# Hybrid attention / ConvFFN trunk on 8 cores: transfers of 128 rows, the heads' outputs and new states interleaved with the state products, shorter norms

### What is the reference?

```
trunk(x):
    for layer i in (0, 1):
        h = rmsnorm(x)
        layer 0: q, k, v, r, gd = h @ w_in            # gated linear attention, 4 heads, keys 128, values 256
                 g = log_sigmoid(gd @ w_gate_up + b) / 16
                 S_new = exp(sum g) * S + sum k_dec^T v;   o = q exp(cumsum g) S + (masked q k^T decay) v
                 x += (rmsnorm_per_head(o) * gain * silu(r)) @ w_out
        layer 1: b, c, u = h @ w_in;  x += (b * conv3(c * u)) @ w_out
        z = rmsnorm(x) @ w_up                          # 1024 -> 2 * 2816
        x += (silu(gate) * up of conv3(z) + bias) @ w_down
    return rmsnorm(x), states, conv caches
```

### What was edited?

- The earlier rows come as four transfers of 128 rows (the last 23 zero) and not two of 105; the later copy of `x` as 128 rows (92, then the rest) and not 92, and ahead of unit 13, with the state, which is in two tiles of its own so that it can land early. The result is stored as 128 rows.
- In the state products' last quarter, the outputs of heads 0 and 1 are formed ahead of it and those of heads 2 and 3 behind it; norm, gate and transpose of `og` go by halves between new-state and projection products.
- The products for the new states are copied from PSUM by ScalarE, and VectorE adds the decayed old states during the first FFN; their store moves to the ninth chunk.
- The first norm uses ScalarE's root and one refinement instead of the shift and three; row norms take `(r * r) * m` in one operation with `m` already times -0.5, and start on the first half's sum.
- The squared norms `rbc2` come from ScalarE, heads are gated in the order 1, 0, 2, 3, and the first products of a phase wait for the low half of the weights only ahead of the products that need it.

```diff
@@ -354,9 +367,8 @@
             x_columns(j)
         load_unit(1)
         sp.dma_start(x[:, :], x_in).then_inc(sem["x_in_done"], 16)
-        for half in range(2):
-            sp.dma_start(before[0:PR, 2 * half:2 * half + 2, :],
-                         before_in[half]).then_inc(before_here[half], 16)
+        for t in range(PT):
+            sp.dma_start(before[:, t, :], before_in[t]).then_inc(before_here[t], 16)
         load_unit(2)
         sp.dma_start(reset[:, :], reset_in).then_inc(sem["reset_done"], 16)
         load_unit(3)
@@ -364,13 +376,14 @@
         sp.dma_start(mask_words[:, :], mask_in).then_inc(sem["mask_in_done"], 16)
         for u in range(4, UNITS):
             load_unit(u)
-            if u == UO + 1:
-                sp.wait_ge(sem["g_full"], KT)
-                sp.dma_start(s0[:, :, :], s0_in).then_inc(sem["s0_done"], 16)
+            if u == UO:
                 sp.wait_ge(sem["ss_done"], 1)
-                sp.dma_start(x[0:R, :], x_later_in).then_inc(sem["x_in_done"], 16)
-            if u == WIDE + MORE:
+                sp.dma_start(x[:, :], x_later_in).then_inc(sem["x_in_done"], 16)
+                sp.wait_ge(sem["v_full"], 2)
+                sp.dma_start(s0_first[:, :, :], s0_in[:, 0:3, :]).then_inc(sem["s0_done"], 16)
+                sp.dma_start(s0_last[:, :], s0_in[:, 3, :]).then_inc(sem["s0_done"], 16)
+            if u == STATE_OUT:
                 sp.wait_ge(sem["snew_done"], 2)
                 sp.dma_start(state_out, snew[:, :, :, :]).then_inc(sem["state_saved"], 16)
             if u == MIX.end:
...
@@ -413,16 +426,22 @@
             s, hs = slot(u), hi_slot(u)
             pe.wait_ge(sem["hi_done"], NTH[u] + 1)
-            pe.wait_ge(sem["lo_done"], NTH[u] + 1)
             pe.wait_ge(sem["xh_done"], half)
             for out, hi, lo, blk, cut, first, last in products:
                 pe.matmul(out, hi, wh[:, hs, blk, cut], start=first, stop=False, skip_group_check=True)
-                pe.matmul(out, hi, wl[s][:, blk, cut], start=False, stop=False, skip_group_check=True)
             if between:
+                pe.wait_ge(sem["lo_done"], NTH[u] + 1)
+                for out, hi, lo, blk, cut, first, last in products:
+                    pe.matmul(out, hi, wl[s][:, blk, cut], start=False, stop=False, skip_group_check=True)
                 between()
             pe.wait_ge(sem["xl_done"], half)
             for out, hi, lo, blk, cut, first, last in products:
-                mm = pe.matmul(out, lo, wh[:, hs, blk, cut], start=False, stop=last, skip_group_check=True)
+                mm = pe.matmul(out, lo, wh[:, hs, blk, cut], start=False, stop=last and between is not None,
+                               skip_group_check=True)
+            if not between:
+                pe.wait_ge(sem["lo_done"], NTH[u] + 1)
+                for out, hi, lo, blk, cut, first, last in products:
+                    mm = pe.matmul(out, hi, wl[s][:, blk, cut], start=False, stop=last, skip_group_check=True)
             mm.then_inc(sem["units_used"], 1)
         def parts(u, products):
...
@@ -582,37 +602,27 @@
             scores(m)
-        for c in range(2):
-            for j in range(2):
-                pe.wait_ge(sem["g_lo_done"], 4 * j + 4)
-                products = []
-                for kk in range(4):
-                    m = 4 * j + kk
-                    for h in (2 * c, 2 * c + 1):
-                        hs = slice(h * P, (h + 1) * P)
-                        products.append((ps[:, 2 + h, 0:DV], g_hi[:, m, hs], g_lo[:, m, hs], kk,
-                                         slice((h % 2) * DV, (h % 2 + 1) * DV), m == 0, m == KT - 1))
-                parts(UV + 2 * c + j, products)
-            if c == 0:
-                pe.wait_ge(sem["kw_done"], 1)
-                for h in range(HEADS):
-                    mm = pe.transpose(ps[:, 0, h * P:(h + 1) * P], kw[:, h, :], ident[:, :])
-                mm.then_inc(sem["kw_full"], 1)
-        pe.wait_ge(job_free[0], 4)
-        pe.wait_ge(job_free[1], 4)
-        pe.wait_ge(sem["qs_done"], 1)
-        pe.wait_ge(sem["s0_done"], 16)
-        for h in range(HEADS):
-            pe.wait_ge(sem["state_done"], h + 1)
-            out = ps[:, B_X + h // 2, (h % 2) * DV:(h % 2 + 1) * DV]
-            pe.matmul(out, AT[:, h, :], v[:, h * DV:(h + 1) * DV], start=True, stop=False, skip_group_check=True)
-            pe.matmul(out, q_seq[:, h, :], s0[:, h, :], start=False, stop=False, skip_group_check=True)
-            mm = pe.matmul(out, q_win[:, h, :], state[:, h, :], start=False, stop=True, skip_group_check=True)
-            if h % 2:
-                mm.then_inc(sem["o_full"], 1)
+        def state_products(c, j):
+            pe.wait_ge(sem["g_lo_done"], 4 * j + 4)
+            products = []
+            for kk in range(4):
+                m = 4 * j + kk
+                for h in (2 * c, 2 * c + 1):
+                    hs = slice(h * P, (h + 1) * P)
+                    products.append((ps[:, 2 + h, 0:DV], g_hi[:, m, hs], g_lo[:, m, hs], kk,
+                                     slice((h % 2) * DV, (h % 2 + 1) * DV), m == 0, m == KT - 1))
+            parts(UV + 2 * c + j, products)
+        def head_outputs(half):
+            for h in (2 * half, 2 * half + 1):
+                pe.wait_ge(sem["state_done"], h + 1)
+                out = ps[:, B_X + h // 2, (h % 2) * DV:(h % 2 + 1) * DV]
+                pe.matmul(out, AT[:, h, :], v[:, h * DV:(h + 1) * DV], start=True, stop=False, skip_group_check=True)
+                pe.matmul(out, q_seq[:, h, :], s0_head(h), start=False, stop=False, skip_group_check=True)
+                mm = pe.matmul(out, q_win[:, h, :], state[:, h, :], start=False, stop=True, skip_group_check=True)
+            mm.then_inc(sem["o_full"], 1)
         def add_states(part):
@@ -621,9 +631,22 @@
                                v[:, h * DV:(h + 1) * DV], start=True, stop=True, skip_group_check=True)
             mm.then_inc(sem["snew_full"], 1)
+        state_products(0, 0)
+        state_products(0, 1)
+        pe.wait_ge(sem["kw_done"], 1)
+        for h in range(HEADS):
+            mm = pe.transpose(ps[:, 0, h * P:(h + 1) * P], kw[:, h, :], ident[:, :])
+        mm.then_inc(sem["kw_full"], 1)
+        state_products(1, 0)
+        pe.wait_ge(job_free[0], 4)
+        pe.wait_ge(job_free[1], 4)
+        pe.wait_ge(sem["qs_done"], 1)
+        pe.wait_ge(sem["s0_done"], 32)
+        head_outputs(0)
+        state_products(1, 1)
         pe.wait_ge(sem["krows_done"], 1)
         add_states(0)
-        add_states(1)
+        head_outputs(1)
         def turn_half(stage, half):
@@ -656,9 +679,10 @@
             return mm
         turn_half(0, 0)
-        turn_half(0, 1)
+        add_states(1)
         project(UO, range(2)).then_inc(sem["units_used"], 1)
         project(UO + 1, range(2)).then_inc(sem["units_used"], 1)
+        turn_half(0, 1)
         project(UO + 2, (0,))
         project(UO + 3, (0,)).then_inc(sem["d_full"], 1)
         project(UO + 2, (1,)).then_inc(sem["units_used"], 1)
...
@@ -751,31 +775,44 @@
             dve.drain()
             return dve.scalar_tensor_tensor(out=r, in0=t, scalar=1.5, in1=r, op0=ALU.add, op1=ALU.mult)
-        def inverse_norm(c, size, width=1, halves=False):
-            cs, rows = slice(c, c + width), R if halves else P
-            if halves:
-                dve.tensor_tensor(ss[0:rows, cs], ss[0:rows, cs], ss[0:rows, SS_LATER:SS_LATER + 1], ALU.add)
-                dve.drain()
-            dve.tensor_scalar(ms[0:rows, cs], ss[0:rows, cs], 1.0 / size, EPS, ALU.mult, ALU.add)
+        def mean_square(stage):
+            cs = slice(stage, stage + 1)
+            dve.wait_ge(sem["ss_done"], 2 * stage)
+            dve.tensor_scalar(nt[0:R, cs], ss[0:R, cs], -0.5 / D, -0.5 * EPS, ALU.mult, ALU.add)
             dve.drain()
-            bits = nt[0:rows, cs].bitcast(I32)
-            dve.tensor_scalar(bits, ms[0:rows, cs].bitcast(I32), 1, None, ALU.logical_shift_right)
+            dve.wait_ge(sem["ss_done"], 2 * stage + 1)
+            return dve.scalar_tensor_tensor(out=ms[0:R, cs], in0=ss[0:R, SS_LATER:SS_LATER + 1], scalar=-0.5 / D,
+                                            in1=nt[0:R, cs], op0=ALU.mult, op1=ALU.add)
+        def newton(stage):
+            cs = slice(stage, stage + 1)
+            r, m, t = rn[0:R, cs], ms[0:R, cs], nt[0:R, cs]
+            dve.scalar_tensor_tensor(out=t, in0=r, scalar=r, in1=m, op0=ALU.mult, op1=ALU.mult)
             dve.drain()
-            dve.tensor_scalar(rn[0:rows, cs].bitcast(I32), bits, -1, ROOT_BITS, ALU.mult, ALU.add)
+            return dve.scalar_tensor_tensor(out=r, in0=t, scalar=1.5, in1=r, op0=ALU.add, op1=ALU.mult)
+        def inverse_norm(stage):
+            cs = slice(stage, stage + 1)
+            mean_square(stage)
+            dve.drain()
+            bits = nt[0:R, cs].bitcast(I32)
+            dve.tensor_scalar(bits, ms[0:R, cs].bitcast(I32), 0x7FFFFFFF, 1, ALU.bitwise_and, ALU.logical_shift_right)
```

(161 more changed lines are left out.)

10 lines of the change are left out of this document (5 added, 5 removed).

### What did one profiled run look like?

How to read it: one execution, slowest core, us unless ns; L and a number is a source line. 1 busy time by engine, 2 the same in 40 slices (tenths; PEclk the granted TensorE clock), 3 DMA queues, 4 the chain that set the end, 5 groups by cost and what they waited for, 6 DMA issues and landing times.

```text
span 435.6 us, 5060 instructions; the slowest of 8 cores (423.5 to 435.6 us)
## 1 busy us (share of the span) xinstructions
PE 395.6 (91%) x1730; PEld 262.2 (60%) x1730; DVE 304.4 (70%) x527; ACT 262.4 (60%) x423; POOL 1.4 (0%) x10
## 2 busy tenths in 40 slices
PE   1996899999998788999999999899998999999990
PEld 1996647788886555655655644566455555556630
DVE  1634688879642877997767866897669977777532
ACT  3652468963273238886677784675646777767530
POOL 1000000000000000000000000000000000000000
PEclk9997899999999689999999999999999999999997
DMA  7999269200069999999999999999999999992001
GB/s 173 316 253 336 103 199 290 91 0 2 0 219 333 342 320 362 316 339 345 345 338 342 348 334 339 325 332 347 341 340 337 342 342 321 342 361 89 2 8 36
DMA packets 17106, 111.62 MB, mean 256 GB/s; under 512 B 2022, under 2 KB 2278, under 8 KB 4318
## 3 DMA queue, kind: packets, MB, share of 16 engines
q1 hardware_dynamic: 17056, 111.10, 76.5%
q10 hardware_dynamic: 24, 0.20, 0.1%
HBM read 109.66 MB, written 1.62 MB: 255 GB/s over the span
## 4 chain that ended last, share of the span: by engine, by line
PE 65%; DVE 11%; DMA 9%; ACT 6%; SPq 3%; issue 2%; DVEq 2%; ACTq 0%
PE ps L706 20%; PE ps L409 9%; PE ps L406 9%; PE ps L405 9%; DVE wl L742 6%; DMA raw<-w_units 5%; DMA before<-x_before 4%; PE ps L520 3%; ACT wh L1113 2%; PE ps L696 2%; PE ps L480 2%; PE ps L576 2%; PE ps L578 1%; PE ps L579 1%; PE ps L558 1%
## 5 line engine op out<-in xcount | busy, mean ns | idle before, releaser
L742 DVE TENSOR_TENSOR wl<-raw,wh 128x2048 fp32r<-128x2048 f32 x67 | 152.4, 2290 | 26.4 <-ACT wh L1113 23.7
L1113 ACT ACTIVATE wh<-raw 128x2048 fp32r<-128x2048 f32 x67 | 127.4, 1909 | 30.3 <-DMA raw<-w_units 16.9
L706 PE MATMUL ps<-raw,hh 128*92 128x512 f32 x208 | 92.8, 592 | 0.0
L405 PE MATMUL ps<-wh,xh 128*92 128x512 f32 x200 | 85.5, 428 | 0.0
L406 PE MATMUL ps<-wh,xl 128*92 128x512 f32 x200 | 78.8, 394 | 0.0
L1029 DVE SCALAR_TENSOR_TENSOR y<-zp,par,y 128x92 f32<-128x92 f32 x192 | 47.8, 310 | 30.3 <-ACTq L1309 28.0
L706 PEld LDWEIGHTS ps<-raw,hh 128*92 128x92 f32 x208 | 32.8, 160 | 46.6 <-issue 44.2
L409 PE MATMUL ps<-wl,xh 128*92 128x512 f32 x200 | 54.6, 395 | 4.3 <-DVE wl L742 4.3
L409 PEld LDWEIGHTS ps<-wl,xh 128*92 128x92 f32 x200 | 31.3, 158 | 20.0 <-DVE wl L742 5.7
L406 PEld LDWEIGHTS ps<-wh,xl 128*92 128x92 f32 x200 | 31.7, 158 | 15.7 <-issue 3.8
L405 PEld LDWEIGHTS ps<-wh,xh 128*92 128x92 f32 x200 | 31.6, 158 | 15.5 <-issue 3.5
(11 more groups left out here) (188 smaller groups left out, 511.0 us busy)
## 6 DMA issues: line engine op xcount, KB each, us to landing
raw<-w_units SPq DMA_DIRECT2D x97, 1024.0 KB, 16.6
xt<-x_t SPq DMA_DIRECT2D x4, 548.0 KB, 10.1
before<-x_before SPq DMA_DIRECT2D x2, 840.0 KB, 17.4
raw<-w_units SPq DMA_DIRECT2D x4, 256.0 KB, 9.6
states<-snew SPq DMA_DIRECT2D x1, 1024.0 KB, 14.5
x<-x_rows SPq DMA_DIRECT2D x1, 512.0 KB
s<-state SPq DMA_DIRECT2D x1, 512.0 KB, 9.5
gfin<-norm_final SPq DMA_DIRECT2D x1, 512.0 KB, 16.1
```

The lines of the kernel that those rows point to most:

```text
L405: pe.matmul(out, hi, wh[:, hs, blk, cut], start=first, stop=False, skip_group_check=True)
L706: mm = pe.matmul(ps[0:R, B_D + half, :], hh[:, r, f, :], raw[slot(u)][:, 2 * f + half, :], start=(g == 0 and f == 0), stop=(g == ph.groups ...
L742: dve.tensor_tensor(wl[s][:, :, :], raw[s][:, :, :], wh[:, hs, :, :].bitcast(F32), ALU.subtract).then_inc(sem["lo_done"], 1)
L1113: act.activation(wh[:, hi_slot(u), :, :], raw[slot(u)][:, :, :], ACT.Copy).then_inc(sem["hi_done"], 1)
```

### How long did it take before?

| | before |
|---|---|
| median of three runs | 437.9 us (437.58 to 438.86) |
| profiled execution: its time / its span | 437.4 us / 435.6 us |
| spans of the 8 cores | 423.5 to 435.6 us, mean granted clock 0.989 to 0.971 |
| busy PE / DVE / ACT | 395.6 (91%) / 304.4 (70%) / 262.4 (60%) us |
| chain that ended last | PE 65%, DVE 11%, DMA 9%, ACT 6% |
| moved by DMA | 111.62 MB, mean 256 GB/s |

### What happened to the run time?

New time over old: 0.9642, so faster.

| | before | after |
|---|---|---|
| median | 437.9 us of three runs (437.58 to 438.86), 438.4 of four | 423.0 us of four runs (421.85 to 423.36) |
| ratio | 1 | 0.9642, 95% interval 0.9612 to 0.9673 |
| spans of the cores | 423.5 to 435.6 us, mean 429.8 | 413.6 to 420.8 us, mean 417.8 |
| granted clock, mean of each core | 0.971 to 0.989 | 0.989 to 0.996 |
| busy PE / DVE / ACT, slowest core | 395.6 / 304.4 / 262.4 us | 388.7 / 302.4 / 267.2 us |

The kernel is 15 us faster, 3.6%.

A forecast was written before the change was run, and what follows sets the result against it. TensorE was taken to bound the kernel, gaining only where it idles, runs at the lower clock, or in the tail. Gains of 7, 9, 2 and 1.5 us, 19.5 in sum, less 1 returned, gave 419.5 us, range 412 to 427.

The forecast's parts named there:

- the two large terms: Kernel start, 7 us gained, and end of the attention, 9 us gained.
- three smaller steps: Three phase starts, 2 us gained; tail, 1.5 us gained; new ScalarE copies and clock losses elsewhere, 1 us returned.
- two terms: End of the attention, 9 us gained, and the tail behind the last issue, 1.5 us gained.
- a third, Phase starts: Three phase starts: shorter norm and later waits for the low halves gain an estimated 2 us.
- a fourth: New copies on ScalarE and what the clock takes back elsewhere return 1 us of the gain.
- Start: Kernel start: the 3.6 us wait for diagonals and 3.0 us lost to the clock go, plus gates' order: 7 us.
- End of the attention: Before the first FFN: early loads and state products covering the heads' norms gain 9 us of 4.3, 4.4 and 3.5.
- What is returned: Across the kernel: new copies on ScalarE and the clock elsewhere give back 1 us of 19.5.
- the way to the other side: First FFN: TensorE, ahead of the weight stream, stalls throughout at the lower clock; 440 us, slower given 0.02.
- Tail: Behind the last issue, 5.5 us: two steps fewer and a store of 128 rows gain 1.5 us.

### Why the prediction came out as it did

The time, 423.0 us, lies within the range given (412 to 427), 3.5 us above the 419.5 forecast. The direction and the two large terms were right, three smaller steps were not. That the time came out this close is in part luck: two terms brought about 1.5 us more each than forecast on the slowest cores, a third brought a loss of 0.6 us in place of a gain of 2, and a fourth, put at a loss of 1 us, cost about 5.

**Main cause.** Most of the gain is the transfers, their shape and their place. On the mean of the cores the start became 5.7 us shorter, the way from there to the first FFN 8.5 us, and the end 3.1 us; 6.4 us were given back inside the first FFN. With the state and the later rows of `x` loaded behind the 14th weight unit as 92 rows, as before, and all else as changed, the kernel took 429.2 us (423.0 with the change whole) and 6.2 of the 8.5 us were gone. With the earlier rows loaded by 105 rows again it took 427.0 us and 2.4 of the 5.7 us were gone, with the result stored by 92 rows 2.8 of the 3.1 us. The interleaved order of the attention's end, which looks like the heart of the change, is worth 0.3 us in its own stretch, and nothing over the whole kernel: with the old order TensorE waits less for weights later, and the spans' mean is 416.3 us, against 417.8.

**Start (forecast 7 us, found 6.9 on the slowest cores, 5.7 on the mean): right, and so was the mechanism.** The step was that TensorE waits for the diagonals of the inverse norm and then works at the lower clock, and that full transfers and a shorter norm end both. On the slowest core TensorE had waited 3.6 us and then worked at a granted clock of 0.74. Both are gone. Of 4.3 us that the diagonals come earlier on the mean, 1.9 are the rows of a transfer (105 put back: 1.9 us later), 1.2 the shorter norm (with the long one put back they came 1.2 us later), and the remaining 1.2 us fit the one square of 1.06 us that no longer stands behind the last rows; that share was not run by itself.

**End of the attention (forecast 9 us, found 10.6 on the slowest cores, 8.5 on the mean): the sum was right, one of its two reasons was not.** The prediction gave it to early loads and to state products that cover the heads' norms. Early loads hold. With the order of the products put back, and the loads early, TensorE waited 1.1 us for the gated heads and not 4.7, and the way to the first FFN was 0.3 us longer. The 4.7 us had been the late weight unit, which VectorE had to split before it gated the heads, more than the norm, as the chain before shows:

```profile
123.58 13.91 DMA raw<-w_units
137.51 1.92 ACT wh L1113
139.45 2.29 DVE wl L742
...
143.44 0.89 DVE og L963 x2
```

The two parts are not independent: in the interleaved order the first heads want the state earlier, so a late state costs up to 4.9 us there, where the kernel before had waited for it on one core, 2.3 us. Of the 8.5 us, 2.3 remain with the loads late; what carries them, the halves or the new states moved out of VectorE's way, was not separated.

**What is returned (forecast 1 us, found about 5 on the mean): the step that missed most.** The prediction named its mechanism as the way to the other side, with stalls all through the first FFN, the lower clock for its gaps and 440 us, and then put almost nothing of it in the sum. It was real, and it came as one stall per core and not all through. Before, TensorE used three units of 1.05 MB in 9.3 us, 339 GB/s, with the DMA engines at a share of 0.99 and 340 GB/s: already equal, held apart only by the lead in the ring. The change moved TensorE ahead by more than the stream: when the first FFN began, 25 or 26 of the 101 weight transfers had landed before the change, and 23 or 24 after it. Landing times of the weights rose from 17.8 to 24.9 us, the lead was used up, and at the end of the first FFN TensorE stood 1.5 to 4.5 us for one unit:

```profile
ACT wh L1156 <- DMA raw<-w_units: 4.5, 1, 4.5
```

Of the 6.4 us by which the first FFN grew on the mean, this wait is 3.0 (3.4 us, 0.4 before), and the lower clock that followed it on seven of the eight cores an estimated 1.7 (1.9 us, 0.2 before); the rest is the phase start, below. With 1 MB less to move (127 of the 128 rows of the new states not stored) the wait and the low clock were gone on all cores, the first FFN took 106.5 us and not 111.5, and the kernel 415.6 and 417.6 us. The work that the change added on ScalarE and VectorE stayed in that kernel, so it is not the cause. The bound could have been worked out ahead: TensorE's lead over the stream grows by what it gains and the stream does not.

**Phase starts (forecast 2 us gained, found 0.6 us lost): wrong.** The step was that a shorter norm and later waits for the low halves of the weights bring the first products of three phases forward. At the second phase, from the last transpose of the new `x` to the first low halves, in the chains before and after:

```profile
270.40 0.33 PE ps L637 x4
270.76 0.54 DVE xh L995
271.93 0.44 DVE xl L1000 x2
275.64 13.30 DVE wl L742 x6
```

```profile
259.66 0.33 PE ps L660 x4
260.02 0.54 DVE xh L1032
261.19 0.44 DVE xl L1037 x2
263.75 0.42 issue
264.41 13.30 DVE wl L766 x6
```

5.24 us became 4.75, and at the third phase 4.88 became 4.39: 0.5 us gained at each. The norm lost one operation in each of three refinements, but an operation on one column takes 0.15 to 0.21 us, and the fused one is the longer. Behind it come the low halves, 13.3 us in a row, unchanged. At the first phase a low half was also moved ahead of the norm, as the chain after shows:

```profile
149.03 2.20 DVE wl L766
153.65 2.30 DVE wl L766
155.99 1.16 PE ps L422 x4
```

From the first product of that phase to the first regular product with low halves it was 9.7 us before on the mean and 11.2 after. TensorE's waits for low halves in between rose from 1.3 to 2.7 us on every core, and they were the same 2.7 us in the kernel without the 1 MB of stores. So 1.5 us were lost there.

**Tail (forecast 1.5 us, found 3.1): mis-sized, for the wrong reason in part.** The prediction split it between two steps fewer and the store. On the slowest cores, from the last product to the first scaling of the result it was 4.2 us before (424.5 to 428.7) and 4.2 after (412.7 to 416.9): the shorter norm gave nothing. All of it is the store, 6.9 us before and 3.9 after from there to the end. With 92 rows put back the store used a DMA share of 0.2 to 0.3, and last product to end was 10.9 us and not 8.1. The Trainium skill, page "DMA: Bandwidth & Descriptors", section "Why a DMA increments its semaphore by 16 and not by 1", says that a transfer runs on the largest number of engines up to 16 that divides the slowest dimension of both its sides; for 92 rows that is 4, and the share of a quarter agrees. For 105 rows it would be 15, by this page an estimated loss of one sixteenth; the trace shows more, 226 to 306 GB/s against 317 to 348 with 128 rows, so that rule explains only a part of it, and the rest stays open.

### What carries over to other kernels?

Read the rows of each transfer before the order of the work: three transfers of awkward row counts and a place in the queue were worth more here than the interleaving around them. When an engine is to be brought forward against a stream that already runs at its full rate, compare landing times, not idle time: before, the DMA engines were at 0.99 and TensorE waited for no weights, and a gain above the ring's lead came back as a wait and as the lower clock behind it, here about 5 of 18 us on the mean. And price each stretch with the others in view: the interleaving that shortened its own stretch by 0.3 us lengthened a later one by 1.8 (the first FFN to the second, 163.4 us against 161.6 with the old order).

### What did the runs show of the hardware?

While transfers of 105 rows of 4 KB ran, a core's DMA engines moved 227 to 290 GB/s (in 24 to 31 us) at a full DMA share. With transfers of 128 rows, which carry 22% more bytes, they moved 317 to 348. From the first scaling of the result to the end, with the store in it as two times 92 rows of 2 KB, it was 6.9 us, and 3.9 with two times 128 rows. A wait of 3.7 us of TensorE was followed by a stretch at a granted clock of 0.76 (36 to 50 us, the kernel with 105 rows), and the same stretch on a core of that kernel that waited 1.4 us was at 1.00. In the changed kernel, a wait of 1.5 us of TensorE for weights left the clock at 1.00 (core 0); waits of 2.5 to 4.5 us on the other seven cores were followed by the lower level, with means of 0.50 to 0.89 in 241 to 246 us.
